# Two transformer blocks on one core: the order of the first units, and cross queries from x before its norm

### What does this kernel compute?

```python
h = _rmsnorm(x, g_mix)                 # x, mem: 256 x 1024, float32
x_q = (h @ w_in)[..., XQ:XQ + 1024]    # w_in also gives the other branches
kv = _rmsnorm(mem, g_mem) @ w_mem_kv
mem_k, mem_v = jnp.split(kv, 2, axis=-1)
y_x = cross_attention(x_q, mem_k, mem_v)     # 4 heads of 256; q and k normed per head
# then: stick-breaking attention and an mLSTM on h, gated sum of three branches,
# feed-forward, and a second block (dilated attention, Mamba-2, feed-forward)

def _rmsnorm(x, g):
    return x * rsqrt(mean(x * x, axis=-1) + EPS) * g
```

### What does the change do?

The weight of head 0's v is fetched ahead of x. The first two units are split in halves on both engines. All products of head 0 run by kinds: the hi*hi products of all depths, then those with x's low part, then those with the weight's low part; k alternates its two column halves within each kind, and its second half gets another PSUM bank. mem's squares are added in pairs ahead of their sums, as x's are. The cross units of q in all four heads take `x * g_mix`, not normed, from other rows of `x_hi` and `x_lo` (`YSB`), and the norm's row is multiplied in when VectorE takes q out of PSUM. The normed x (`H0`), which all else needs, is made on VectorE in turn 1 of the cross loop, its high part on ScalarE in turn 1 and its low part on VectorE in turn 2. The fetches of `tab` and most of `cst` are issued later. Ready signals of later stages share counters (`y_hi`, `y_lo`).

```diff
 # fetches
                     load(sp, k, mem_k[::-1])
+                    load(sp, v, mem_v[::-1])
                     quarters(res[:, :, :], a["x_t"], "x_in")
-                    load(sp, v, mem_v)
                     load(sp, q, x_q)
 # ScalarE
-            for n in (0, 4):
-                act.wait_ge(S(f"w_first{n}"), 16)
-                A(w_hi[:, 0, n:n + 4], raw[:, 0, n:n + 4], ACT.Copy).then_inc(S("w_hi0_half" if n == 0 else "w_hi0"), 1)
-            next(ahead)
+            def early_hi(u):
+                next(ahead)
+                for n in (0, 4):
+                    act.wait_ge(S(f"w_early{u}_{n}"), 16)
+                    A(w_hi[:, u, n:n + 4], raw[:, u, n:n + 4], ACT.Copy)\
+                        .then_inc(S(f"w_hi{u}_half" if n == 0 else f"w_hi{u}"), 1)
+            def x_square(b):
+                v = slice(2 * b, 2 * b + 2)
+                A(mix[:, v], res[:, v], ACT.Square).then_inc(S("x_sq"), 1)
+            def x_normed(b):
+                act.wait_ge(S("x_n"), b + 1)
+                A(rows(x_hi, H0 + 2 * b, 2), mix[:, 2 * b:2 * b + 2], ACT.Copy).then_inc(S("xn_hi"), 1)
+            early_hi(0)
             act.wait_ge(S("eps"), 1)
             act.wait_ge(S("mem_ss"), 1)
             inv_rms(mem_row, bank(6, T), D).then_inc(S("mem_rs"), 1)
+            early_hi(1)
+            act.dma_start(tab[:, :], a["thin"]).then_inc(S("tab"), 16)
+            act.dma_start(cst[:, 2 * P:], a["consts"][:, 2 * P:]).then_inc(S("cst_in"), 16)
             for b in range(4):
-                v = slice(2 * b, 2 * b + 2)
                 act.wait_ge(S(f"x_in{b // 2 * 4}"), 16)
-                A(mix[:, v], res[:, v], ACT.Square).then_inc(S("x_sq"), 1)
-            split()
-            act.wait_ge(S("x_ss"), 1)
-            inv_rms(cells(4096, T), bank(7, T), D).then_inc(S("x_rs"), 1)
-            split()
-            for b in range(4):
-                act.wait_ge(S("x_n"), b + 1)
-                A(rows(x_hi, H0 + 2 * b, 2), mix[:, 2 * b:2 * b + 2], ACT.Copy).then_inc(S("x_hi"), 1)
+                for k in (2 * b, 2 * b + 1):
+                    last = A(x_hi[:, YSB + k], res[:, k], ACT.Identity, scale=pc("g_mix", k))
+                last.then_inc(S("x_hi"), 1)
+            x_square(0)
+            x_square(1)
+            split()
+            x_square(2)
+            x_square(3)
...
-            cross_v(0)
             cross_square_k(0)
+            split()
+            act.wait_ge(S("x_ss"), 1)
+            inv_rms(x_row, bank(7, T), D).then_inc(S("x_rs"), 1)
+            cross_v(0)
             act.wait_ge(S("tab"), 16)
             A(thin_hi, tab[:, 0:40 * KT], ACT.Copy).then_inc(S("thin_hi"), 1)
             split()
-            split()
... in cross(i, j)
                 split()
+                if i == 1:
+                    for b in range(4):
+                        x_normed(b)
                 act.wait_ge(S("c_y"), j + 1)
 # VectorE
+            def mem_pair(b):
+                dve.wait_ge(S("mem_sq"), b + 1)
+                v = cells(2048, KT, T)
+                tt(v[:, 2 * b], v[:, 2 * b], v[:, 2 * b + 1], ALU.add).then_inc(S("mem_pair"), 1)
             for b in range(4):
...
                 tt(cells(2048, KT, T)[:, v], memt[:, v], memt[:, v], ALU.mult).then_inc(S("mem_sq"), 1)
+                if b:
+                    mem_pair(b - 1)
+            mem_pair(3)
... mem_lo, as before
+            early_lo(0)
+            early_lo(1)
             for b in range(4):
+                dve.wait_ge(S("x_hi"), b + 1)
+                for k in (2 * b, 2 * b + 1):
+                    last = stt(x_lo[:, YSB + k], res[:, k], pc("g_mix", k), x_hi[:, YSB + k].bitcast(FP32),
+                               ALU.mult, ALU.subtract)
+                last.then_inc(S("x_lo"), 1)
+            def x_normed(b):
+                for k in (2 * b, 2 * b + 1):
+                    last = stt(mix[:, k], res[:, k], pc("g_mix", k), x_row, ALU.mult, ALU.mult)
+                last.then_inc(S("x_n"), 1)
+            def cross_q(i):
+                u = cross_units(i)[1]
+                finished(dve, u)
+                tt(c_kq[:, 2:4], unit_bank(u), bc(x_row, 2), ALU.mult).then_inc(taken(u), 1)
             cross_k(0)
             dve.wait_ge(S("mem_ct"), 1)
             V.tensor_copy(mem_col, bank(5, 2, P)[:, :, 0:1].rearrange("p a b -> p (a b)")).then_inc(S("mem_col"), 1)
+            x_pair(0)
+            x_pair(1)
+            split()
+            x_pair(2)
+            x_pair(3)
             split()
             dve.wait_ge(S("x_rs"), 1)
-            for b in range(4):
-                for k in (2 * b, 2 * b + 1):
-                    last = stt(mix[:, k], res[:, k], pc("g_mix", k), cells(4096, T), ALU.mult, ALU.mult)
-                last.then_inc(S("x_n"), 1)
-            split()
-            for b in range(4):
-                low(H0 + 2 * b, mix[:, 2 * b:2 * b + 2], "x_hi", b + 1, "x_lo")
+            cross_q(0)
             dve.wait_ge(S("tab"), 16)
             dve.wait_ge(S("thin_hi"), 1)
             tt(thin_lo, tab[:, 0:40 * KT], thin_hi.bitcast(FP32), ALU.subtract).then_inc(S("thin_lo"), 1)
             split()
-            evac(cross_units(0)[1], c_kq[:, 2:4])
-            split()
... in cross(i, j)
                 last.then_inc(S("c_pn"), 1)
+                for b in range(4):
+                    if i == 1:
+                        x_normed(b)
+                    if i == 2:
+                        low(H0 + 2 * b, mix[:, 2 * b:2 * b + 2], "xn_hi", b + 1, "xn_lo")
                 dve.wait_ge(S("c_t"), j + 1)
                 V.tensor_copy(c_pT, bank(5, 2, T)).then_inc(S("c_pt"), 1)
-                evac(U("cross", i, 1, 3), c_kq[:, 2:4])
+                if i < 4:
+                    cross_q(i)
+                else:
+                    evac(U("cross", i, 1, 3), c_kq[:, 2:4])
 # TensorE
+            def early(u, o, at, tok, kind, hi, lo):
+                dst = bank(3, T) if u == 0 and o else unit_bank(u)[:, o]
+                cols = slice(o * P, (o + 1) * P)
+                wt, xt = ((w_hi, x_hi), (w_hi, x_lo), (w_lo, x_hi))[kind]
+                for k in range(KT):
...
+                    if tok:
+                        l, r = xt[:, at + k, cols], wt[:, u, k, :]
+                    else:
+                        l, r = wt[:, u, k, cols], xt[:, at + k, :]
+                    last = nc.tensor.matmul(dst, l, r, start=kind == 0 and k == 0, stop=kind == 2 and k == KT - 1)
+                return last
             for b in range(4):
-                pe.wait_ge(S("mem_sq"), b + 1)
-                for k in (2 * b, 2 * b + 1):
-                    last = mm(bank(6, T), ones, cells(2048, KT, T)[:, k], k == 0, k == KT - 1)
+                pe.wait_ge(S("mem_pair"), b + 1)
+                last = mm(bank(6, T), ones, cells(2048, KT, T)[:, 2 * b], b == 0, b == 3)
             last.then_inc(S("mem_ss"), 1)
-            first_unit()
+            k, q, v = cross_units(0)
+            for kind in range(3):
+                for o in range(2):
+                    last = early(k, o, M0, FP, kind, "mem_hi", "mem_lo")
+            last.then_inc(S(f"unit{k}"), 1)
+            for kind in range(3):
+                early(v, 0, M0, TOK, kind, "mem_hi", "mem_lo")
+            pe.wait_ge(S("ident"), 16)
+            pe.wait_ge(S("mem_rs"), 1)
+            for t in range(2):
+                last = tr(bank(5, 2, P)[:, t], mem_row[:, t * P:(t + 1) * P])
+            last.then_inc(S("mem_ct"), 1)
+            for kind in range(3):
+                last = early(v, 1, M0, TOK, kind, "mem_hi", "mem_lo")
+            last.then_inc(S(f"unit{v}"), 1)
+            for kind in range(3):
+                early(q, 0, YSB, FP, kind, "x_hi", "x_lo")
             for b in range(4):
                 pe.wait_ge(S("x_pair"), b + 1)
                 last = mm(bank(7, T), ones, mix[:, 2 * b], b == 0, b == 3)
             last.then_inc(S("x_ss"), 1)
-            pe.wait_ge(S("cst_in"), 32)
-            pe.wait_ge(S("mem_rs"), 1)
-            for t in range(2):
-                last = tr(bank(5, 2, P)[:, t], mem_row[:, t * P:(t + 1) * P])
-            last.then_inc(S("mem_ct"), 1)
+            for kind in range(3):
+                last = early(q, 1, YSB, FP, kind, "x_hi", "x_lo")
+            last.then_inc(S(f"unit{q}"), 1)
...
-            unit(v, M0, TOK)
-            unit(q, H0, FP, lo=("x_lo", 0, 2))
+            pe.wait_ge(S("cst_in"), 16)
             for i in range(1, 5):
                 k, q, v = (U("cross", i, n, 3) for n in range(3))
-                mem = M0 if i < 4 else H0
+                mem, x = (M0, YSB) if i < 4 else (H0, H0)
+                if i == 4:
+                    pe.wait_ge(S("xn_lo"), 4)
...
-                half(q, 0, H0)
+                half(q, 0, x)
```

More of the change, by code:

```diff
@@ L169, in build @@
         mem_row, mem_col = small[:, 384:640], small[:, 208:210]
+        x_row = cells(7168, T)
         dtc, acs = (small[:, n:n + 64].rearrange("p (t h) -> p t h", t=2) for n in (256, 320))
@@ L189, in load @@
```

(110 more changed lines are left out.)

### What did one profiled run look like?

The page is one execution under the profiler, slowest core; times in us unless marked ns, Lnnn a source line. Parts: engine busy times, 40 slices in busy tenths (PEclk is TensorE's granted clock), DMA queues, the critical chain, the costliest instruction groups (busy, mean ns, idle before and its releaser), DMA issues.

```text
span 1257.2 us, 22332 instructions
## 1 busy us (share of the span) xinstructions
PE 1219.3 (97%) x9844; PEld 1195.9 (95%) x9844; DVE 808.8 (64%) x894; ACT 661.0 (53%) x768; POOL 10.5 (1%) x23
## 2 busy tenths in 40 slices
PE   7999999999999999999998999999999997999996
PEld 6999999999999999999998998999999997999996
DVE  6665666777655566775446757888864555777443
ACT  6544445677543445544334558898964344545330
POOL 0000000000000000000000000000000000000000
PEclk9999999999999999999999999999999998999998
DMA  8553455545555544656564545565555652656540
GB/s 296 168 155 114 135 151 151 151 143 174 191 181 181 188 155 150 195 173 217 185 189 139 185 147 172 155 196 159 162 178 174 201 168 67 197 172 224 179 135 34
DMA packets 210241, 210.28 MB, mean 167 GB/s; under 512 B 6476, under 2 KB 207564, under 8 KB 210144
## 3 DMA queue, kind: packets, MB, share of 16 engines
q1 hardware_dynamic: 207600, 200.30, 50.5%
q0 software_dynamic: 1968, 7.64, 2.1%
q10 hardware_dynamic: 576, 0.90, 0.2%
HBM read 207.73 MB, written 1.09 MB: 166 GB/s over the span
## 4 chain that ended last, share of the span: by engine, by line
PE 87%; DVE 7%; ACT 4%; issue 1%; DMA 0%; ACTq 0%; DVEq 0%
PE ps L236 78%; PE ps L1404 7%; DVE w_lo L204 2%; ACT w_hi L198 1%; DVE arena L1034 1%; PE ps L1407 1%; PE ps L245 1%; DVE arena L1170 1%; DVE res L1176 1%; DMA arena<-in_mem_t 0%; ACT L568 0%; DVE arena L1063 0%; DVE arena L1292 0%; ACT L404 0%; DVE x_lo L1142 0%
## 5 line engine op out<-in xcount | busy, mean ns | idle before, releaser
L236 PE MATMUL ps<-x_hi,w_hi 128*128 128x256 f32 x2752 | 790.6, 287 | 13.8 <-DVE x_lo L1142 9.3
L236 PE MATMUL ps<-x_lo,w_hi 128*128 128x256 f32 x2752 | 780.2, 284 | 0.0
L236 PE MATMUL ps<-x_hi,w_lo 128*128 128x256 f32 x2752 | 780.1, 283 | 0.0
L204 DVE TENSOR_TENSOR w_lo<-raw,w_hi 128x2048 fp32r<-128x2048 f32 x188 | 430.1, 2291 | 231.7 <-ACT w_hi L198 231.7
L236 PEld LDWEIGHTS ps<-x_hi,w_hi 128*128 128x128 f32 x2752 | 529.5, 192 | 20.5 <-issue 14.9
L236 PEld LDWEIGHTS ps<-x_lo,w_hi 128*128 128x128 f32 x2752 | 529.8, 193 | 0.8
L236 PEld LDWEIGHTS ps<-x_hi,w_lo 128*128 128x128 f32 x2752 | 529.4, 192 | 0.0
L198 ACT CAST w_hi<-raw 128x2048 fp32r<-128x2048 f32 x188 | 355.9, 1899 | 116.6 <-PE ps L236 113.8
L236 PE MATMUL ps<-w_hi,x_hi 128*128 128x256 f32 x240 | 69.8, 291 | 2.5 <-DVE w_lo L204 2.5
L1404 PE MATMUL ps<-arena 128*128 128x256 f32 (+3 forms) x448 | 68.8, 347 | 2.3 <-DVE arena L1292 2.3
L236 PE MATMUL ps<-w_lo,x_hi 128*128 128x256 f32 x240 | 68.6, 286 | 0.0
(11 more groups left out here) (177 smaller groups left out, 697.9 us busy)
## 6 DMA issues: line engine op xcount, KB each, us to landing
raw<-in_w_in SPq DMA_DIRECT2D x170, 512.0 KB, 4.7
raw<-in_w_ff SPq DMA_DIRECT2D x64, 512.0 KB, 4.5
raw<-in_w_up SPq DMA_DIRECT2D x32, 512.0 KB, 4.7
raw<-in_w_down SPq DMA_DIRECT2D x32, 512.0 KB, 4.5
raw<-in_w_mem_kv SPq DMA_DIRECT2D x16, 512.0 KB, 4.8
raw<-in_w_out SPq DMA_DIRECT2D x16, 512.0 KB, 4.6
raw<-in_w_ssm_proj SPq DMA_DIRECT2D x16, 512.0 KB, 4.7
raw<-in_w_x_proj SPq DMA_DIRECT2D x8, 512.0 KB, 4.6
```

The costliest lines, as they stand in the source:

```text
L204: nc.vector.tensor_tensor(w_lo[:, s], raw[:, s], w_hi[:, s].bitcast(FP32), ALU.subtract)\
L236: last = nc.tensor.matmul(dst, l, r, start=start and k == 0 and m == 0, stop=stop and k == nk - 1 and m == 2)
```

### How fast was the old version?

| | |
|---|---|
| time, median of 3 | 1259.17 us (1257.33 to 1259.24) |
| profiled execution | 1259.04 us, span 1257.2 us, granted clock 0.988 |
| busy | PE 97%, weight loads (PEld) 95%, VectorE (DVE) 64%, ScalarE (ACT) 53% |
| chain that ended last | PE 87%, DVE 7%, ACT 4% |
| DMA | 210.28 MB, mean 167 GB/s |

### What happened to the run time?

Run time stayed within half a per cent, down by 0.21%.

The changed kernel takes 1255.52 us (median of 9 runs, 1254.88 to 1256.02) where the kernel before, run beside it, takes 1258.58 (1256.36 to 1259.28). The ratio is 0.9979, with a 95% interval from 0.997 to 0.9988: faster by 0.12% to 0.3%. The profiled execution has a span of 1253.9 us, 3.3 less than before.

The account below looks back on a forecast made before the run. TensorE sets the opening's pace but is not fed: wait 2.4 plus slow stretch 1.8 give -4.2 us, with 0.5 gained at the first unit and about the same lost at the second head's sums; 1255.0 us, range 1252.3 to 1258.0.

Parts of the forecast that it names:

- 2.4 of wait and 1.8 of slow clock: Opening, TensorE before and during v's 48 matmuls: removing the wait (19.15 to 21.58) and slow stretch (7.52 - 5.75) saves 4.2 us.
- all later stages shift whole: After the opening: later stages are TensorE's, so the whole sum of -4.2 us carries through to the end.
- the fetch: Opening: v's weight fetched before x lets its split halves stand behind the first unit's on ScalarE and VectorE; within the 4.2 us.
- The missed term: the first unit: First unit, k's products: halved sums of mem's squares were expected to gain another 0.5 us.
- a slow first unit: Strongest way to slower: PE idle before 11 us, VectorE's longer queue and the norm overrunning its gap give 1261 us; slower 0.05.
- The term for the second head's sums: Second head's sums wait for the pair on VectorE, since q's eviction precedes more splits: loses about 0.5 us.
- The norm of x was to fit into a gap of 3.39 us: Head 1, VectorE: the normalisation of x, 3.25 us, returns in a gap of 3.39 us and should just fit.

### Why was the prediction nearly right, and one of its terms was not?

**The main cause.** In the kernel before, TensorE stood idle for 2.4 us between the products of k and those of v, waiting for VectorE's split of v's weight, and ran the next 48 matmuls in 7.52 us instead of about 5.75, at a granted clock that fell to 0.50 from 23.0 to 26.3 us. The change takes both away. In its trace TensorE goes from k through v and q without a wait and at full clock. From the end of k's products (17.18 us before, 17.69 after) to the moment q leaves PSUM (34.93 and 31.26) it takes 13.57 us instead of 17.75: 4.18 us less. The prediction had 4.2 for this step, 2.4 of wait and 1.8 of slow clock, and it held. So did its step that all later stages shift whole: of ScalarE's weight splits, one that started at 64.64 us starts 3.27 us earlier, one that started at 640.78 is 3.32 earlier, and one that started at 941.19 is 3.27 earlier.

**It needs two of the change's parts together.** With v's split put back behind x's parts, all else as changed, TensorE waited 2.98 us for it and the first attention sums started at 39.43 us instead of 35.27 (38.54 before the change); the kernel took 1260.15 us. With only the norm of x put back ahead of q, q waited for x's low part until 28.9 us, the sums started at 38.78, and the kernel took 1258.12 us, 1.0001 of the time before. Removing one wait only moves TensorE to the next, and behind each of these waits the clock fell: to 0.64 on average from 20.0 to 23.4 us with v's split late, to 0.52 from 29 to 31 us with the norm back. The wait of 1.25 us that the changed kernel keeps ahead of those sums brought no drop (1.00 from 35 to 39 us). Whether these two parts carry the gain without the others, the running by kinds and the later fetches of `tab` and `cst`, was not run.

**What was wrong in the mechanism: the fetch.** The prediction began with v's weight being fetched ahead of x. That is not what fills the wait: with x fetched first again the sums started at 35.16 us, and k's end to the sums took 17.59 us against 17.58. What counts is the place of v's split in the queues of ScalarE and VectorE. That run still fetched `tab` and most of `cst` late: in it the second half of v's weight was there for ScalarE by 15.52 us, where before the change ScalarE waited for v's weight until 17.07. What the later fetches are worth stays open.

**The clock's share was shown by itself.** With five matmuls whose results nobody uses put into the wait of the kernel before, v took 6.02 us at a full granted clock instead of 7.52, and the stretch from k to the sums fell by 1.26 us. So idling slowed the matmuls. But that kernel's time was 1.0006 of the time before (0.9996 to 1.0015): its trace starts the sums 0.99 us earlier, keeps that lead to 640 us and loses it in drops of the clock near 662 and 921 us. A microsecond won in the opening is not bound to reach the end, since later waits of TensorE cost more or less from one execution to the next.

**The missed term: the first unit.** The prediction expected 0.5 us from halved sums of mem's squares. In the trace k's products did begin earlier, at 10.49 us instead of 11.08, but they ended 0.51 us later: the first 16 came at 0.2 us each and took 3.36 us, where before the change they came at 0.12 us each. That is chance to a large part. With the same instructions on TensorE up to there, k ended at 17.22 us in the kernel with the norm back and at 16.64 in the one with v's split late. With the sums unpaired again it ended at 17.99. What the pairing is worth stays open. The prediction had named a slow first unit, but only as the way to a slower kernel.

**The term for the second head's sums was right.** The prediction expected to lose about 0.5 us where sums that stand between the second head's products wait for VectorE; these are the first attention sums. From q's eviction to them it takes 4.01 us instead of 3.61, so 0.40 us are lost: a small split (0.48 us) now stands between the two. The norm of x was to fit into a gap of 3.39 us that VectorE had in the attention of the first head; its 3.25 us do, and 0.22 us of idling are left there.

**The sum.** 4.18 - 0.51 - 0.40 = 3.27 us, which is what the two traces differ by at the sums and again, within 0.03, at the end. It reaches the end unchanged in these two executions, whose late drops of the clock are alike (0.83 over 660 to 670 us in both, 1.00 over 920 to 925). Predicted were 4.2 us. The measured medians differ by 3.06 us, and the ratio's interval allows 1.5 to 3.8. That the forecast time of 1255.0 us is off by only 0.5 is in part luck: it was reckoned from 1259.17 us, and beside the changed kernel the kernel before had a median of 1258.58; two more groups of its runs had 1257.69 and 1258.25.

### What carries over to other kernels?

Where one engine waits for others in turn, list all its next waits and remove them together; here each of two removals brought no gain without the other. Price a wait of TensorE with the slow matmuls behind it: here 2.4 us of idling cost 4.2. When the effect sought is near the spread of the runs, compare landmarks in two traces, and stretches between landmarks, rather than ends.

### What did the runs show of the hardware?

TensorE's rate after its first instructions is not the same from one execution to the next: with identical instructions up to there, k's first 16 matmuls took 3.36 us in the changed kernel, 3.03 us in the one with the norm back and 2.41 us in the one with v's split late. The Trainium skill, TensorE: Matmul & The Clock Gate, section Part 1, the HAM clock gate, says that "the default state is throttled, and activity releases the throttle", and that one kernel shows different numbers of slow matmuls from run to run. The traces agree with it: these three durations differ, and in each of the three the matmuls that follow come at 0.12 us each.

The granted clock of the windows did not show this first slow stretch. It reads 1.00 while the matmuls come at 0.2 us each, about the pace that v's matmuls had before the change at a granted 0.50 (0.21 us each). For the start, durations and counts are the better witness (windows of the changed kernel, then of the one before, with TensorE's busy time and count first):

```profile
10.50:13.60 3.10, 3.10 (x18) 3.01 (x17) 3.10 (x7) 2.74 (x5) 0.00 (x0) 1.00 1.09 375
```

```profile
23.00:26.30 3.30, 3.30 (x18) 3.30 (x17) 3.30 (x6) 1.89 (x3) 0.00 (x0) 0.50 0.90 305
```

A wait of TensorE of one length brings a drop of the clock in some executions and not in others. A wait of 2.07 us near 921 us stands in all seven traces, and two of them show a drop there (0.66 over 920 to 925 us, 1.00 in the others). A wait of 2.3 us near 767 us stands in all seven too, and six show a drop there (0.79 or 0.80 over 764 to 772 us, 1.00 in the one with the norm back).

The runs of the kernel before spread over 1256.0 to 1259.7 us, those of the changed kernel over 1254.9 to 1256.0. The spread goes with the mean granted clock of the run: of 32 runs of the kernel before, the nine at 0.988 took 1258.85 to 1259.74 us and the 23 at 0.990 or 0.991 took 1256.04 to 1258.38. That the later drops (near 663, 768 and 922 us) make the difference fits, but was not tested by itself.
